# Key rotation on one engine, and a new order of the key's high and low parts, in an attention and convolution kernel on eight cores

## The edit

The cosine product moves from GpSimd to VectorE, right behind the sine product. On VectorE the add follows at once, then the query's rotation, and the key's low parts come before the query's; each low part waits for its own high part alone. On ScalarE the key's high parts come before the query's. On GpSimd the split of the next key weights waits until the key's low parts are done. On TensorE the wait for that split moves from the start of a head's key product to the first product that reads the low part of the weights.

```diff
     def on_tensor(pe):
-        def key_step(kt):
+        def key_step(kt, h=0):
...
-            for part, (wt, h) in enumerate(((wk_hi, h_hi), (wk_hi, h_lo), (wk_lo, h_hi))):
+            for part, (wt, hs) in enumerate(((wk_hi, h_hi), (wk_hi, h_lo), (wk_lo, h_hi))):
+                if h > 0 and kt == 0 and part == 2:
+                    pe.wait_ge(kv_lo, at_kv[("k", h)] + 1)
...
-                    pe.wait_ge(kv_lo, at_kv[("k", h)] + 1)
+                    pe.wait_ge(kv_hi, at_kv[("k", h)] + 1)
...
             copy_transposed(g, 0)
+            key_high(h)
             query_high(h)
-            key_high(h)
             filler(h, 1)
...
-        def key_cos(h):
-            pool.wait_ge(k_swapped, h + 1)
-            if h == 0:
-                pool.wait_ge(rope_in, 32)
-            nc.gpsimd.tensor_mul(straight[:], straight[:], rope[:, 0, :]).then_inc(k_cos, 1)
-
...
-        key_cos(0)
+        pool.wait_ge(k_lo_done, 2)
         split_low(("k", 1))
...
-            key_cos(h)
             if h < HEADS - 1:
+                pool.wait_ge(k_lo_done, 2 * h + 2)
                 split_low(("k", h + 1))
...
             nc.vector.tensor_mul(turned[:, 0:L], turned[:, 0:L], rope[:, 1, :]).then_inc(k_sin, 1)
+            nc.vector.tensor_mul(straight[:], straight[:], rope[:, 0, :]).then_inc(k_cos, 1)
...
         def key_low(h):
-            dve.wait_ge(k_hi_done, 2 * h + 2)
             for mp in range(2):
+                dve.wait_ge(k_hi_done, 2 * h + mp + 1)
...
             if h < HEADS:
                 key_rope(h)
+                key_add(h)
                 query_rope(h)
             copy_transposed(g, 1)
             if h < HEADS:
-                key_add(h)
+                key_low(h)
                 query_low(h)
-                key_low(h)
             copy_transposed(g, 3)
```

More of the change, by code:

```diff
@@ L313, in on_tensor @@
     def on_tensor(pe):
-        def key_step(kt):
+        def key_step(kt, h=0):
             w = slice(kt * P, (kt + 1) * P)
-            for part, (wt, h) in enumerate(((wk_hi, h_hi), (wk_hi, h_lo), (wk_lo, h_hi))):
+            for part, (wt, hs) in enumerate(((wk_hi, h_hi), (wk_hi, h_lo), (wk_lo, h_hi))):
+                if h > 0 and kt == 0 and part == 2:
+                    pe.wait_ge(kv_lo, at_kv[("k", h)] + 1)
                 for bank, at, n in ((3, 0, BANK), (4, BANK, BANK), (5, L, LC)):
-                    last = nc.tensor.matmul(ps[:, bank, 0:n], wt[:, w], h[:, kt, at:at + n],
+                    last = nc.tensor.matmul(ps[:, bank, 0:n], wt[:, w], hs[:, kt, at:at + n],
                                             start=(kt == 0 and part == 0), stop=(kt == KT - 1 and part == 2))
@@ L520, in on_tensor @@
                 for kt in KEY_STEPS[s]:
-                    last = key_step(kt)
+                    last = key_step(kt, h)
             last.then_inc(k_ready, 1)
```

## The computation

```python
def rotate_half_axial(x):
    x0, x1, x2, x3 = jnp.split(x, 4, axis=-1)
    return jnp.concatenate([-x1, x0, -x3, x2], axis=-1)

def apply_rope(x, cos, sin):
    ...
    return x * cos + rotate_half_axial(x) * sin

def _diff_attend(qb, k_all, v_all, lam):
    s = jnp.einsum('bhmqd,bhmkd->bhmqk', qb, k_all).astype(jnp.float32) * (ATT_DK ** -0.5)
    p = jax.nn.softmax(s, axis=-1)
    a = (p[:, :, 0] - lam * p[:, :, 1]).astype(v_all.dtype)
    return jnp.einsum('bhqk,bhkd->bhqd', a, v_all)
```

## The kernel as it stood

| what | value |
|---|---|
| time, median of 3 runs | 524.23 us (523.69 to 524.74) |
| profiled execution, its time | 524.84 us |
| its span on the slowest core (core 5) | 523.1 us |
| spans of all cores | 518.7 to 523.1 us |
| TensorE busy | 478.5 us (91%) |
| VectorE busy | 335.5 us (64%) |
| ScalarE busy | 258.3 us (49%) |
| GpSimd busy | 165.3 us (32%) |
| mean granted TensorE clock, core 5 | 0.924 |

### One profiled run, no edit

The page is one execution under the profiler, slowest core; times in us unless marked ns, Lnnn a source line. Parts: engine busy times, 40 slices in busy tenths (PEclk is TensorE's granted clock), DMA queues, the critical chain, the costliest instruction groups (busy, mean ns, idle before and its releaser), DMA issues.

```text
span 523.1 us, 8072 instructions; the slowest of 8 cores (518.7 to 523.1 us)
## 1 busy us (share of the span) xinstructions
PE 478.5 (91%) x3204; PEld 445.9 (85%) x3204; DVE 335.5 (64%) x448; ACT 258.3 (49%) x476; POOL 165.3 (32%) x118
## 2 busy tenths in 40 slices
PE   2397999995999999999999999999998979999993
PEld 2386999885889889889979989989988969999992
DVE  1266665578677677787777786674571552677954
ACT  2656843253633524723723643543564845566642
POOL 2657270113334015045015054113013025654123
PEclk9998989997888999998999998999997978889998
DMA  7987981244095020376020456120195545756501
GB/s 253 334 275 245 290 289 40 81 122 121 2 269 173 2 80 13 111 208 234 1 80 2 122 145 218 41 81 0 52 273 180 179 145 158 198 168 199 164 2 40
DMA packets 21205, 73.09 MB, mean 140 GB/s; under 512 B 2736, under 2 KB 4144, under 8 KB 21040
## 3 DMA queue, kind: packets, MB, share of 16 engines
q1 hardware_dynamic: 21168, 72.58, 45.0%
HBM read 72.05 MB, written 0.52 MB: 139 GB/s over the span
## 4 chain that ended last, share of the span: by engine, by line
PE 81%; DVE 5%; DMA 4%; issue 4%; ACT 2%; POOL 2%; SPq 1%; POOLq 0%; DVEq 0%; ACTq 0%
PE keep_ps L328 22%; PE keep_ps L319 21%; PE keep_ps L1147 15%; PE keep_ps L368 7%; PE keep_ps L336 6%; PE keep_ps L400 4%; DMA at_unit<-in_w_scale 2%; DMA at_unit<-in_w_shift 2%; PE keep_ps L389 2%; PE keep_ps L1235 1%; PE keep_ps L470 1%; PE keep_ps L1150 1%; DVE cf_conv L1579 1%; POOL at_straight L766 1%; DVE at_q_raw L870 0%
## 5 line engine op out<-in xcount | busy, mean ns | idle before, releaser
L328 PE MATMUL keep_ps<-at_wv_hi,at_h_hi 128*128 128x256 f32 x320 | 93.4, 292 | 0.0
L328 PE MATMUL keep_ps<-at_wv_lo,at_h_hi 128*128 128x256 f32 x320 | 92.1, 288 | 0.0
L328 PE MATMUL keep_ps<-at_wv_hi,at_h_lo 128*128 128x256 f32 x320 | 92.1, 288 | 0.0
L619 ACT ACTIVATE at_prob<-keep_ps,at_peak 79x1280 f32<-79x1280 f32 x32 | 42.4, 1326 | 83.0 <-DVE at_peak L820 47.5
L745 POOL TENSOR_SCALAR at_prob<-at_prob,at_weight 79x1280 f32<-79x1280 f32 x16 | 21.4, 1335 | 170.5 <-DVE at_weight L829 170.1
L820 DVE TENSOR_REDUCE at_peak<-keep_ps 79x1 f32<-79x1280 f32 x32 | 47.5, 1485 | 41.2 <-PE keep_ps L368 41.2
L328 PEld LDWEIGHTS keep_ps<-at_wv_hi,at_h_hi 128*128 128x128 f32 x320 | 63.5, 199 | 0.7
L328 PEld LDWEIGHTS keep_ps<-at_wv_hi,at_h_lo 128*128 128x128 f32 x320 | 64.0, 200 | 0.0
L328 PEld LDWEIGHTS keep_ps<-at_wv_lo,at_h_hi 128*128 128x128 f32 x320 | 63.5, 198 | 0.0
L1147 PE MATMUL keep_ps<-cf_h,cf_unit 128*128 128x158 f32 (+1 forms) x384 | 57.1, 313 | 3.7 <-ACT cf_h L1323 3.7
L1147 PEld LDWEIGHTS keep_ps<-cf_h,cf_unit 128*128 128x128 f32 x384 | 55.9, 211 | 3.9 <-issue 3.9
(11 more groups left out here) (187 smaller groups left out, 914.1 us busy)
## 6 DMA issues: line engine op xcount, KB each, us to landing
cf_unit<-in_w_f SPq DMA_DIRECT2D x40, 512.0 KB, 4.5
at_unit<-in_mod_t SPq DMA_DIRECT2D x32, 512.0 KB, 8.1
at_unit<-in_w_f SPq DMA_DIRECT2D x16, 512.0 KB, 4.6
st_xs<-in_x_t SPq DMA_DIRECT2D x8, 640.0 KB, 9.2
at_unit<-in_w_scale SPq DMA_DIRECT2D x8, 512.0 KB, 10.1
at_unit<-in_w_shift SPq DMA_DIRECT2D x8, 512.0 KB, 9.9
at_kv_raw<-in_w_k SPq DMA_DIRECT2D x8, 512.0 KB, 9.1
at_kv_raw<-in_w_v SPq DMA_DIRECT2D x8, 512.0 KB, 5.9
```

The lines of the kernel that those rows point to most:

```text
L328: last = nc.tensor.matmul(out, h[:, kt, tok], w[:, kt // 4, cols], start=(kt == 0 and part == 0), stop=(kt == KT - 1 and part == 2))
L619: nc.scalar.activation(prob_of(g, s), score_banks(g, s), ACT.Exp, bias=peak[0:QROWS, s:s + 1], accum_out=total[0:QROWS, s:s + 1]).then_inc ...
```

## Forecast, written ahead of the run

TensorE was taken to bound the kernel where the change acts, except in the first-to-second-head handover, whose chain runs through VectorE. Moving the gate product forward 3.0 us gave 524.2 - 3.0 = 521.2 us, between 519.4 and 523.6 us.

## On the chip

The kernel now needs 0.7% less time.

The changed kernel takes 521.17 us (median of 5 runs, 520.44 to 522.07) against 524.74 us of the kernel before (523.69 to 526.82): the ratio is 0.993, with a 95% interval of 0.9912 to 0.9949. The forecast was 521.2 us. In the traces of the later runs some pairs of cores had a mean granted clock of 0.915 to 0.932 and others 0.967 or more in the same execution, so figures of these runs are means over the cores above 0.96 unless the text says otherwise.

The account below looks back on a forecast made before the run.

Parts of the forecast that it names:

- That TensorE bounds the later heads, so that only the first handover pays: TensorE is saturated from the second head's stage on, except in the first-to-second-head handover: 29.02 us busy of 35.
- That the key's add ends 4.4 us sooner and the releasing copy 3.0 us sooner: First-to-second-head handover: add's end about 120.5 us instead of 124.9, ScalarE's copy start 124.5 instead of 127.5 us.
- That the split would hold the query's low parts by some 2.4 us, hidden: First-to-second-head handover: low parts may be held to about 129 us; next scores would start near 131 us.
- That nothing is gained elsewhere: Outside the first-to-second-head handover the gain is slack, so only 3.0 us come off 524.2 us.
- no idle time: From the second head's stage on: TensorE busy 35.00 us of 35.00, so work taken off VectorE or GpSimd buys nothing.
- That the later split, by holding a value load and the modulation weights behind it, could cost three handovers 1 to 2 us each: Split 5 us later; VectorE sums those weights ahead of score maxima; about 525.5 us; chance of slower by over 0.2%: 0.07.

## Review

### Why the forecast came out

The measured gain is 3.57 us (524.74 to 521.17 us) where 3.0 us were forecast (524.2 to 521.2). That the time came out at 521.2 us to the decimal is luck: over five runs the kernel before stands 0.5 us above the forecast's base, the gain is 0.6 us larger than forecast, and the two cancel.

**The main cause is contention between GpSimd and VectorE in the first handover.** In the kernel before, two small query products on VectorE took 2.11 and 2.45 us instead of 0.32 us each, since each waited for a GpSimd instruction to end: the first for the key's cosine product, the second for the split of the next key weights. That is 2.11 + 2.45 - 0.64 = 3.92 us in a chain of 12.06 us (from VectorE's key shuffle to ScalarE's copy that lets TensorE's third gate product start), and in this handover TensorE has too little other work to hide it: it waited 3.9 us for a copy behind these products and 1.8 us for ScalarE's copy. Moving the split alone out of the query's way, with everything else as before, brought the chain from 12.05 to 9.92 us, 2.13 us for a product that fell from 2.46 to 0.31 us. Moving the cosine alone to VectorE freed both products; it cost 1.2 us of VectorE's own time and 0.75 us more on the sine product, which the early split now met: 12.05 - 3.92 + 1.2 + 0.75 = 10.1 us, measured 10.04. Keeping the cosine on GpSimd in the new order gave 10.10 us, and putting the split alone back on the query in the changed kernel brought one query product back to 2.32 us. All together give 9.01 us. The rest of the sum is order: the query's rotation and a copy (1.8 us without the contention) no longer stand ahead of the key's add, while the cosine product does (1.3 us), and the query's high parts now stand ahead of ScalarE's copy (1.3 us): 3.92 + 1.8 - 1.3 - 1.3 = 3.1 us, measured 3.05. The Trainium skill, page "SBUF — State Buffer", section "Summary: rules for kernel authors", says that when a VectorE instruction has two SBUF inputs while a GpSimd instruction reads SBUF, the second one to issue blocks until the first is done. The traces agree, with 2.11 us for a 0.32 us product of two inputs that ended just after the GpSimd instruction it met. A shuffle of 1.38 us, with one input, ran inside a GpSimd instruction of 3.42 us unhindered.

**Where the time went, step by step.**

- That TensorE bounds the later heads, so that only the first handover pays: held at the clock of the measured comparison. The first handover fell from 25.41 to 22.44 us, and the six later ones with the work between them from 243.38 to 243.20 us. With the change made in the first handover alone the handover took 22.45 us, in a mean over cores at unlike clocks; where the clock is alike it is 2.5 us below the kernel before, against 3.6 us with the whole change, whose third gate product met a higher granted clock.
- That the key's add ends 4.4 us sooner and the releasing copy 3.0 us sooner: the add's end went from 9.44 to 5.08 us after the shuffle's start, the copy from 12.06 to 9.01 us. This is the term that carried the sum, and it was right to 0.1 us.
- That the split would hold the query's low parts by some 2.4 us, hidden: one of four took 2.35 instead of 0.32 us. It stayed hidden on seven of the eight cores, on the slowest by less than was thought: the copy behind the low parts ended 0.17 us before the gate product did. On the eighth core that product took only 2.97 us, and TensorE waited 0.69 us.
- That nothing is gained elsewhere: missed by half a microsecond in the mean span (0.11 at the start, 0.18 in the later heads, 0.20 behind them), none of which is tied to a wait. At a higher granted clock it missed by more. On cores near 0.97 the change saved 6.7 us of span: besides 3.6 us in the first handover, 1.6 us before the first score product and 1.3 us in the later heads. At start-up the same contention stretches the first key's sine product to 3.46 us and its add to 3.31 us instead of 1.23 us each; a faster TensorE then waited 1.0 us for a value copy, and with the change it does not. With the cosine left on GpSimd and only the add freed of the split, this gain was there all the same. In later handovers TensorE waited 1.1 to 1.5 us for a copy on two of the four cores, and at most 0.4 us with the change. The step read "no idle time" as slack, without asking how much slack was left.
- That the later split, by holding a value load and the modulation weights behind it, could cost three handovers 1 to 2 us each: did not happen. VectorE's waits for these weights in the later heads are 3.7 us in all on the slowest core, where they were 4.5 us, and none of the six later handovers grew. In two of them the chain that ended last now passes through VectorE's sums of these weights, so little slack may be left there; TensorE shows no wait.

### What to carry to other kernels

Where a short VectorE instruction takes several times its usual time and ends just after a GpSimd instruction does, as the query products did here (2.11 and 2.45 us for 0.32), suspect that it was waiting and that its busy time is not work. Before moving work off GpSimd, see whether it is enough to start the GpSimd instruction elsewhere: one added wait recovered 2.13 of the chain's 3.05 us here. A stage in which TensorE is busy throughout has slack of an unknown size. At start-up it was used up where the clock was higher: in the kernel before TensorE waited there on all four cores near 0.97 and on one of the twelve at 0.915 to 0.932. So such waits should be read again on a run with a higher granted clock.

### What the hardware showed beyond that

A row of small VectorE products lost time to a GpSimd instruction once here, not at each product: of the query's four low parts the first took 0.32 us, the second 2.35 us beside the split of 2.47 us, the others 0.32 us. Which of two engines lost went by which started first. On core 5 of the kernel before, VectorE's sine product started 0.05 us ahead of GpSimd's cosine product in the first handover: they took 1.23 and 3.40 us. At start-up it started 0.02 us behind it: they took 3.46 and 2.39 us.

TensorE's clock fell in the first handover of both kernels. On the slowest core of the changed kernel it stood idle from 121.5 to 123.9 us; then the granted clock was 0.50, the lower of the two levels (1.2 of 2.4 GHz), and 0.52 over the third gate product, which took 4.49 us where the second, of the same shape, took 2.36 us at 1.00. The lines give the stretch, its length, the busy time of PE, PEld, DVE, ACT and POOL, the granted clock and the DMA share and rate:

```profile
121.50:123.90 2.40, 0.00 (x1) 0.04 (x1) 2.30 (x8) 1.85 (x2) 0.00 (x0) 0.96 0.00 0
123.90:126.20 2.30, 2.18 (x8) 1.91 (x8) 2.27 (x2) 2.20 (x7) 0.00 (x0) 0.50 0.00 0
126.25:130.70 4.45, 4.45 (x17) 4.45 (x18) 4.17 (x6) 0.40 (x1) 2.47 (x1) 0.52 0.11 22
```

So the 2.4 us of idle time that are left cost about twice on this core: as idle time, and as some 2 us of a slower product behind it. It was not so on every core: on core 4, after a wait of 1.87 us, the clock over the third gate product was 0.80, and the product took 2.97 us.
